# A hybrid RG-LRU and mLSTM block on eight cores: merge groups, gate rows, exponentials and small statistics in other places

### What does this kernel compute?

```python
xn = rms_norm(x, g_pre)
proj = jnp.einsum("bsd,de->bse", xn, w_in)        # r_x r_z m_x m_z m_o m_i m_f gate_r gate_m
# recurrent branch
u = causal_dwconv(r_x, rg_conv_w, rg_conv_b)
h_r = rg_lru(u, headwise(u, rg_w_a) + rg_b_a, headwise(u, rg_w_x) + rg_b_x, rg_lambda)
y_r = h_r * silu(r_z)
# rg_lru: r, i = sigmoid(gates); log_a = -8 * r * softplus(-lam); a = exp(log_a)
#         h = a * h_prev + sqrt(-expm1(2 * log_a)) * (i * u)
# mLSTM branch, 4 heads of 256, chunks of 128
c = silu(causal_dwconv(m_x, ml_conv_w, ml_conv_b))
q, k, v = headwise(c, ml_w_q), headwise(c, ml_w_k) / 16, headwise(m_x, ml_w_v)
h_m = sigmoid(m_o) * mlstm_chunkwise(q, k, v, m_i + ml_b_i, log_sigmoid(m_f + ml_b_f))
y_m = (layer_norm(h_m) * ml_norm_g + ml_skip * c) * silu(m_z)
# merge and output
y = sigmoid(gate_r) * (y_r @ w_branch_r) + sigmoid(gate_m) * (y_m @ w_branch_m)
out = x + rms_norm(y @ w_out, g_post)
```

### What does the change do?

- The 32 merge groups of a tile are spread over all four periods as 10, 10, 9 and 3 (before: 11, 11, 10 and 0). The rings of branch outputs grow from 12 to 14 blocks, paid for by scanning into `ti` instead of `hh`.
- The gate preparation of tiles after the first uses rows of `c32` and `xs` instead of rows of the merge buffers.
- The exponentials of the decay (step RA on ScalarE) become steps RE behind the second and the third chunk, one block each.
- The mean of squares, in the norm and in the output norm, moves from VectorE to GpSimd, ahead of the power that stands there.
- At the start GpSimd issues four weight loads, then converts the gate weights (now loaded in float32 by SyncE) and computes the first powers; the other loads and the diagonals of the convolutions come after them.
- The slots of a group are loaded one by one, each when it is free and at its own place in the order.

```diff
-NYR = 12
-NYM = 12
+NYR = 14
+NYM = 14
@@ gap_steps
-    if h < 3 and t > 0:
+    if t > 0:
         merge = [(k, t - 1, d, 0) for d in range(KC) for k in ("GM", "GR", "BM", "BR")]
-        share = merge[11 * h:11 * h + 11]
-        for gap, n in zip(gaps, ((2, 0, 1, 1, 1, 2, 1, 1, 1, 1), (1, 1, 1, 1, 1, 2, 1, 1, 1, 1),
-                                 (1, 1, 1, 1, 1, 1, 1, 1, 1, 1))[h]):
+        counts = ((1, 0, 1, 1, 1, 2, 1, 1, 1, 1), (1, 1, 1, 1, 1, 1, 1, 1, 1, 1),
+                  (1, 1, 1, 1, 1, 1, 1, 1, 1, 0), (0, 1, 1, 1, 0, 0, 0, 0, 0, 0))
+        done = sum(sum(c) for c in counts[:h])
+        for gap, n in zip(gaps, counts[h]):
             for _ in range(n):
-                gap.append(share.pop(0))
+                gap.append(merge[done])
+                done += 1
@@ period
         yield ("L2", t, h, s - 1)
+        if s < 3:
+            yield ("RE", t, h, s - 1)
         yield from gaps[5 + s]
@@ steps
-    yield ("DM", -1, 3, 0)
-    yield ("DR", -1, 3, 0)
     yield ("X1", 0, 0, 0)
...
         yield ("X3", 0, 0, s)
+    yield ("DM", -1, 3, 0)
+    yield ("DR", -1, 3, 0)
@@ build
-    g_lf, g_B, g_A = trm[0:4, 0, :], y1[0:4, :], trm[0:4, 1, :]
+    def gate_rows(t):
+        if t == 0:
+            return trm[0:4, 0, :], y1[0:4, :], trm[0:4, 1, :]
+        return c32[0:4, 0, :], xs[0:4, :].bitcast(F32), c32[0:4, 1, :]
@@ ring plan
-        waits = []
-        for k in range(slot, slot + w):
-            if held[k] is not None:
-                svs, last_use = held[k]
+        waits = [[] for _ in range(w)]
+        when = []
+        for k in range(w):
+            if held[slot + k] is not None:
+                svs, last_use = held[slot + k]
                 at = max(at, last_use)
-                waits += [sv for sv in svs if sv not in waits]
-        if not first:
-            waits += [STORED[kind, cc] for cc in range(c, c + w)]
-            at = max(at, STORE_STEP[kind, c])
+                waits[k] += svs
+            if not first:
+                waits[k].append(STORED[kind, c + k])
+                at = max(at, STORE_STEP[kind, c])
+            when.append(at)
...
-        LOADS_AT.setdefault((where, first), []).append((st, t, i, s, waits))
+        for k in range(w):
+            where = when[k] + 4 if first and when[k] >= 0 else when[k]
+            assert where < x
+            LOADS_AT.setdefault((where, first), []).append((st, t, i, s, k, waits[k]))
@@ scalar_program
             elif st == "GA":
                 q.wait_ge(pe_if, t + 1)
                 q.wait_ge(v_set, 7)
-                q.wait_ge(v_yT, 8 * t - 8)
+                q.wait_ge(a_cb, 2 * (4 * t - 1) + 2)
+                q.wait_ge(p_scm, 2 * (4 * t - 1) + 2)
@@
-            elif st == "RA":
-                for p in range(2):
-                    m = 2 * g + p
-                    cp = 2 * i + p
-                    q.wait_ge(a_ti, 2 * m + 1)
-                    q.wait_ge(v_hs, 2 * m - 3)
-                    q.act(a_t[:, p, :], tr[:, p, :], AF.Exp, ...).then_inc(a_a, 1)
-                    q.act(a2s[:, p, :], tr[:, p, :], AF.Exp, ...).then_inc(a_a, 1)
+            elif st == "RE":
+                q.wait_ge(a_ti, 2 * n + 1)
+                q.wait_ge(v_hs, 2 * n - 3)
+                q.act(a_t[:, s, :], tr[:, s, :], AF.Exp, ...).then_inc(a_a, 1)
+                q.act(a2s[:, s, :], tr[:, s, :], AF.Exp, ...).then_inc(a_a, 1)
@@ vector_program
-            if st == "X1":
-                q.wait_ge(a_ss, 4 * t + s + 1)
-                q.wait_ge(p_rstd, 4 * t + s - 3)
-                q.ts(ms[:, s:s + 1], ss[:, s:s + 1], 1.0 / D, EPS, ALU.mult, ALU.add).then_inc(v_ms, 1)
@@
-            elif st == "WM":
-                k = 4 * t + i
-                osl = i % 2
-                q.wait_ge(a_ss2, 2 * k + 2)
-                q.wait_ge(p_rs2, k - 1)
-                q.tt(ms2[:, osl:osl + 1], ss2[:, osl, 0:1], ss2[:, osl, 1:2], ALU.add).then_inc(v_m2, 1)
-                q.wait_ge(v_m2, 2 * k + 1)
-                q.ts(ms2[:, osl:osl + 1], ms2[:, osl:osl + 1], 1.0 / D, 4.0 * EPS, ALU.mult, ALU.add).then_inc(v_m2, 1)
@@ gpsimd_program
-        q.wait_ge(p_set, 1)
-        q.dma(wif[:, :, 0:4], wif_d[:, :, 0:4]).then_inc(ld_wif, 16)
-        q.dma(wif[:, :, 32:36], wif_d[:, :, 4:8]).then_inc(ld_wif, 16)
...
+        ahead = LOADS_AT[-1, True]
         q.wait_ge(ld_x[1], 16)
-        for k, ld in enumerate(LOADS_AT[-1, True]):
+        for ld in ahead[:4]:
             first_weights(*ld)
-            if k in small:
-                ...
+        q.wait_ge(p_set, 1)
+        q.wait_ge(ld_wif, 16)
+        q.cp(wif[:, :, 0:4], wif32[:, :, 0:4]).then_inc(p_wif, 1)
+        q.cp(wif[:, :, 32:36], wif32[:, :, 4:8]).then_inc(p_wif, 1)
@@
             if st == "X1":
                 k = 4 * t + s
-                q.wait_ge(v_ms, k + 1)
+                q.wait_ge(a_ss, k + 1)
+                q.ts(ms[:, s:s + 1], ss[:, s:s + 1], 1.0 / D, EPS, ALU.mult, ALU.add).then_inc(p_ms, 1)
+                q.wait_ge(p_ms, k + 1)
                 q.wait_ge(a_xs, k - 3)
                 q.tt(rstd[:, s:s + 1], ms[:, s:s + 1], neghalf[:, 0:1], ALU.pow).then_inc(p_rstd, 1)
+                if k == 3:
+                    ...
+                    for k2, ld in enumerate(ahead[4:]):
+                        first_weights(*ld)
+                        ...
@@
             elif st == "WM":
                 k = 4 * t + i
                 osl = i % 2
-                q.wait_ge(v_m2, 2 * k + 2)
+                q.wait_ge(a_ss2, 2 * k + 2)
+                q.tt(ms2[:, osl:osl + 1], ss2[:, osl, 0:1], ss2[:, osl, 1:2], ALU.add).then_inc(p_m2, 1)
+                q.wait_ge(p_m2, 2 * k + 1)
+                q.ts(ms2[:, osl:osl + 1], ms2[:, osl:osl + 1], 1.0 / D, 4.0 * EPS, ALU.mult, ALU.add).then_inc(p_m2, 1)
+                q.wait_ge(p_m2, 2 * k + 2)
                 q.wait_ge(v_ob, 2 * k - 2)
                 q.tt(rs2[:, osl:osl + 1], ms2[:, osl:osl + 1], neghalf[:, 0:1], ALU.pow).then_inc(p_rs2, 1)
@@ sync_program
         for k in range(4):
             input_rows(k)
+        q.dma(wif32, wif_d).then_inc(ld_wif, 16)
```

More of the change, by code:

```diff
@@ L323, in build @@
     a2s = sb("a2s", [128, 2, T])
-    hh = sb("hh", [128, 2, T])
     tz = sb("tz", [128, 2, T])
@@ L364, in build @@
     wkT = yT[:, 4:8, :].rearrange("p a (b c) -> p (a b) c", b=2)
-    g_lf, g_B, g_A = trm[0:4, 0, :], y1[0:4, :], trm[0:4, 1, :]
+    def gate_rows(t):
+        if t == 0:
+            return trm[0:4, 0, :], y1[0:4, :], trm[0:4, 1, :]
+        return c32[0:4, 0, :], xs[0:4, :].bitcast(F32), c32[0:4, 1, :]
+    wif32 = szm[:, 0, 0:64].rearrange("p (a b) -> p a b", b=8)
     ps = es.enter_context(nc.psum_tensor("ps", [128, 8, 512], F32))
@@ L401, in build @@
         sem(n) for n in ("a_c", "a_cb", "a_mz", "a_q", "a_v", "a_to", "a_C", "a_hn", "a_tf", "a_ss2")]
-    v_set, v_ms, v_xnT, v_gst, v_g, v_gx, v_rh, v_wt, v_rxb, v_u, v_b, v_hs, v_hh, v_yr = [
-        sem(n) for n in ("v_set", "v_ms", "v_xnT", "v_gst", "v_g", "v_gx", "v_rh", "v_wt", "v_rxb", "v_u", "v_b",
+    v_set, v_xnT, v_gst, v_g, v_gx, v_rh, v_wt, v_rxb, v_u, v_b, v_hs, v_hh, v_yr = [
+        sem(n) for n in ("v_set", "v_xnT", "v_gst", "v_g", "v_gx", "v_rh", "v_wt", "v_rxb", "v_u", "v_b",
                          "v_hs", "v_hh", "v_yr")]
@@ L408, in build @@
                          "v_t1", "v_ym")]
-    v_y1, v_y2, v_yT, v_m2, v_ob = [sem(n) for n in ("v_y1", "v_y2", "v_yT", "v_m2", "v_ob")]
-    p_set, p_rstd, p_dgR, p_hoR, p_hiR, p_dgM, p_hoM, p_hiM, p_c0, p_h0, p_scm, p_rs, p_rs2, p_out = [
+    v_y1, v_y2, v_yT, v_ob = [sem(n) for n in ("v_y1", "v_y2", "v_yT", "v_ob")]
+    p_set, p_rstd, p_dgR, p_hoR, p_hiR, p_dgM, p_hoM, p_hiM, p_c0, p_h0, p_scm, p_rs, p_ms, p_m2, p_rs2, p_out, p_wif = [
         sem(n) for n in ("p_set", "p_rstd", "p_dgR", "p_hoR", "p_hiR", "p_dgM", "p_hoM", "p_hiM", "p_c0", "p_h0",
-                         "p_scm", "p_rs", "p_rs2", "p_out")]
+                         "p_scm", "p_rs", "p_ms", "p_m2", "p_rs2", "p_out", "p_wif")]
     ROUND = (0, 1, 2, 3, 6)
@@ L519, in build @@
             STORE_STEP[kind, c] = x
-        where = at + 4 if first and at >= 0 else at
-        assert where < x
-        LOADS_AT.setdefault((where, first), []).append((st, t, i, s, waits))
+        for k in range(w):
+            where = when[k] + 4 if first and when[k] >= 0 else when[k]
+            assert where < x
+            LOADS_AT.setdefault((where, first), []).append((st, t, i, s, k, waits[k]))
     def slot_of(st, t, i, s):
@@ L577, in tensor_program @@
             ns = 4 * g + s
+            g_lf, g_B, g_A = gate_rows(t)
             tsl = slice(s * 128, (s + 1) * 128)
@@ L591, in tensor_program @@
             elif st == "GA":
-                q.wait_ge(ld_wif, 32)
+                q.wait_ge(p_wif, 2)
                 q.wait_ge(v_xnT, 4 * t + 4)
@@ L758, in scalar_program @@
                 q.wait_ge(ld, value)
-                q.wait_ge(v_ms, k - 3)
+                q.wait_ge(p_ms, k - 3)
                 q.wait_ge(a_ss, k)
```

(76 more changed lines are left out.)

### What does the profiler show before the change?

The page is one execution under the profiler, slowest core; times in us unless marked ns, Lnnn a source line. Parts: engine busy times, 40 slices in busy tenths (PEclk is TensorE's granted clock), DMA queues, the critical chain, the costliest instruction groups (busy, mean ns, idle before and its releaser), DMA issues.

```text
span 1740.2 us, 27779 instructions; the slowest of 8 cores (1724.9 to 1740.2 us)
## 1 busy us (share of the span) xinstructions
PE 1552.9 (89%) x8800; PEld 814.6 (47%) x8800; DVE 1052.0 (60%) x2356; ACT 1039.7 (60%) x1725; POOL 471.5 (27%) x1066
## 2 busy tenths in 40 slices
PE   1877799998999889999999989998999989999695
PEld 0444454454455445554455544554455544455342
DVE  1455656665666675666766666566756665666632
ACT  2666656665666755776566666666556665566511
POOL 5333233223222222222411232222312233220202
PEclk9888889998999999999999999999999999999898
DMA  9956548765634354442844345442744337342654
GB/s 150 218 111 150 127 92 194 179 179 170 218 118 137 110 187 158 140 121 77 268 121 133 129 148 193 127 127 85 233 150 144 101 119 223 115 128 83 226 152 145
DMA packets 130632, 260.52 MB, mean 150 GB/s; under 512 B 16312, under 2 KB 16696, under 8 KB 130488
## 3 DMA queue, kind: packets, MB, share of 16 engines
q1 hardware_dynamic: 115784, 235.65, 42.3%
q0 software_dynamic: 14704, 23.09, 9.1%
HBM read 244.02 MB, written 37.75 MB: 162 GB/s over the span
## 4 chain that ended last, share of the span: by engine, by line
PE 59%; DVE 20%; ACT 7%; issue 6%; DMA 4%; POOL 2%; SPq 1%; DVEq 0%; POOLq 0%; ACTq 0%
PE ps L560 57%; DVE s_hh L77 4%; DVE s_a2s L66 2%; DVE s_scm L74 2%; DVE s_Cst L74 2%; DMA s_ring<-wbf 2%; ACT L63 2%; DMA wbf<-s_ring 1%; DVE s_ymT L66 1%; ACT s_a2s L63 1%; DVE s_to_ L74 1%; DMA s_xt<-x 1%; SPq L87 1%; DVE s_hh L74 1%; PE ps L647 1%
## 5 line engine op out<-in xcount | busy, mean ns | idle before, releaser
L560 PE MATMUL ps<-s_xnT,s_ring 128*128 128x512 bf16 x3072 | 709.3, 382 | 6.9 <-DVE s_scm L74 4.9
L560 PEld LDWEIGHTS ps<-s_xnT,s_ring 128*128 128x128 bf16 x3072 | 300.4, 99 | 356.0 <-issue 26.1
L63 ACT ACT_TABLE_LOAD x107 | 137.3, 1283 | 62.2 <-PE ps L560 59.7
L63 ACT ACTIVATE s_trm<-ps 128x512 f32<-128x512 f32 x128 | 75.5, 594 | 147.1 <-PE ps L560 147.1
L560 PE MATMUL ps<-s_ring,s_yT 128*128 128x512 bf16 x512 | 130.0, 410 | 22.6 <-DMA s_ring<-wbf 20.8
L66 POOL TENSOR_TENSOR s_rs<-s_epsv,s_neghalf 128x4 f32<-128x4 f32 x32 | 32.6, 1020 | 401.5 <-DVE s_epsv L74 401.5
L63 ACT ACTIVATE s_hn<-s_to_,s_nmr,s_rs 128x256 bf16<-128x256 f32 x128 | 66.3, 588 | 114.4 <-DVE s_nmr L74 114.4
L74 DVE SCALAR_TENSOR_TENSOR s_hh<-ps,s_hh 128x512 f32<-128x512 f32 x64 | 44.1, 690 | 148.1 <-ACT s_tz L63 148.1
L560 PE MATMUL ps<-s_ring,s_xnT 128*128 128x256 bf16 x1024 | 132.6, 287 | 0.0
L71 POOL TENSOR_SCALAR s_scm<-s_c,s_pv 128x512 f32<-128x512 f32 x64 | 44.3, 692 | 300.2 <-DVE s_ymT L66 300.2
L560 PE MATMUL ps<-s_ymT,s_ring 128*128 128x512 bf16 x512 | 120.9, 379 | 5.0 <-DVE s_scm L74 2.7
(11 more groups left out here) (141 smaller groups left out, 2655.3 us busy)
## 6 DMA issues: line engine op xcount, KB each, us to landing
s_ring<-wbf SPq DMA_DIRECT2D x624, 256.0 KB, 3.2
s_xt<-x SPq DMA_DIRECT2D x63, 512.0 KB, 4.4
s_ring<-wbig POOLq DMA_DIRECT2D x80, 256.0 KB, 7.2
wbf<-s_ring SPq DMA_DIRECT2D x80, 256.0 KB, 5.6
out<-s_xt SPq DMA_DIRECT2D x32, 512.0 KB, 5.7
s_yT<-wqkv POOLq DMA_DIRECT2D x2, 512.0 KB, 15.5
s_obuf<-x SPq DMA_DIRECT2D x1, 512.0 KB, 12.1
s_wv<-wqkv POOLq DMA_DIRECT2D x1, 512.0 KB, 22.0
```

The source lines that it names most:

```text
L63: return self.on(self.eng.activation(out, in_, func, **kw))
L560: return q.on(eng.matmul(out, lhsT, rhs, start=start, stop=stop))
```

### What were the times without the change?

| | before |
|---|---|
| median of 3 runs | 1745.85 us (1743.22 to 1747.26) |
| profiled execution: its own time / its span | 1741.76 us / 1740.2 us |
| TensorE busy | 1552.9 us (89%) |
| VectorE busy | 1052.0 us (60%) |
| ScalarE busy | 1039.7 us (60%) |
| GpSimd busy | 471.5 us (27%) |
| granted TensorE clock, mean of each core | 0.959 to 0.964 |
| DMA, mean | 150 GB/s |

### What happened to the run time?

The kernel now needs 3.7% less time.

| | before | after |
|---|---|---|
| times | 1743.22 to 1750.61 us | 1680.74 and 1681.70 us |
| ratio | 1 | 0.9625, 95% interval 0.9589 to 0.9661 |
| spans of the eight cores, profiled execution | 1724.9 to 1740.2 us | 1648.3 to 1679.1 us |
| TensorE busy | 1552.9 us (89%) | 1535.6 us (91%) |
| granted clock, mean of each core | 0.959 to 0.964 | 0.964 to 0.974 |

The change makes the kernel 3.75% faster, about 65 us. The forecast was 1714 us with a range from 1698 to 1735 us, so the direction held and the size did not. Runs in which one die of the chip ran at a lower clock than the other are left out of all times and ratios here.

A forecast was written before the change was run, and what follows sets the result against it. The prediction took TensorE, busy 89% of the span, to bound the kernel and priced its idle time: 7 + 12 + 9 + 8 + 2 - 6 = 32 us saved, so 1714 us, likely between 1698 and 1735.

The forecast's parts named there:

- the start: Head of the kernel: first power near 22, everything behind it 8.5 us earlier, 1.5 us given back; net 7 us.
- the wait that the merge groups fill: Fourth period: three merge groups stand where TensorE waits 13.8 us for the RY step's product; 12 us taken away.
- the periods they leave: First three periods: each loses a merge group, TensorE has less to do while VectorE's state updates run late; 5 us lost.
- the output weights: Fourth period: slot-by-slot loading ends waits for output weights in four tiles of seven, of 17.4 us in all; 9 us.
- the clock behind them: Matmuls behind output-weight waits run slow, an estimated 4 us a tile; half counted back in four tiles, 8 us.
- the means of squares: Norms: VectorE no longer stands behind ScalarE's squares; worth an estimated 2 us.
- the exponentials: Chunk steps on ScalarE: moving the exponentials there was called neutral.
- the gates' start: Start of the gates: it now waits for the skip product on GpSimd; 1 us lost.

### Why the size was wrong though the direction was right

**What made the kernel faster.** A core works through tiles of four periods. The main cause is the work of three merge groups in the fourth period of each tile, where TensorE waited for VectorE's product of the recurrent branch's scan and its gate (the RY product): with the groups alone put back the kernel took 28 us more (ratio to the kernel before 0.9787 instead of 0.9625). Next come the exponentials in the chunk steps, 17 us (0.9722), and the weight slots loaded one by one, 11 us (0.9686). The means of squares on GpSimd (0.9629 with them put back) and the order at the start (0.9634) make no difference that these runs resolve; the new start alone on the old kernel gains 4.2 us (0.9976, interval 0.9960 to 0.9991). The five costs of taking a part back add to 58 us of 65, and each is known to an estimated 7 to 10 us; the rest lies within that, or in parts that do each other's work.

The forecast was 32 us: 7 for the start, 12 for the wait that the merge groups fill less 5 for the periods they leave, 9 and 8 for the output weights and the clock behind them, 2 for the means of squares, nothing for the exponentials, and less 1 for the gates' start. Two of its steps failed, 21 us short at the merge groups and 17 us short at the exponentials, more than the 33 us by which the sum was short. The start and the output weights, 7 and 17 us in the forecast, measured less, so their misses hid a part of it.

**The term put at nothing: the exponentials, spread over the chunk steps, were called neutral.** They are worth 17 us. The forecast took TensorE to stop mostly at the start and in two places of the fourth period. But the same list of waits of the kernel before, between 217 and 1640 us, holds these three, which stand in the chunk steps:

```profile
PE ps L560 <- DVE s_Cst L74: 14.2, 12, 1.8
...
PE ps L560 <- DVE s_den L66: 10.7, 16, 1.2
PE ps L560 <- DVE s_scm L74: 9.8, 21, 0.9
```

They add to 34.7 us, beside 37.7 us for the output weights and the RY product, and the forecast priced none of them. In the changed kernel they add to 14.8 us (2.1, 7.1 and 5.6); with the exponentials alone put back, they and the wait for ScalarE's cast of the state add to 31.5 us. The cause shows in the timeline of the kernel before, in a third period:

```profile
1172.84 0.81 ACT L63 ACTIVATE s_a_t<-s_tr,s_cvh 128x512 f32<-128x512 f32 x1
1173.56 0.80 ACT L63 ACTIVATE s_a2s<-s_tr,s_cv 128x512 f32<-128x512 f32 x1
...
1174.27 0.80 ACT L63 ACTIVATE s_a_t<-s_tr,s_cvh 128x512 f32<-128x512 f32 x1
...
1174.97 0.80 ACT L63 ACTIVATE s_a2s<-s_tr,s_cv 128x512 f32<-128x512 f32 x1
1175.67 1.04 ACT L63 ACTIVATE s_xs<-s_xt 128x1024 bf16<-128x1024 f32 x1
...
1176.91 0.15 DVE L71 TENSOR_SCALAR s_ms<-s_ss 128x1 f32<-128x1 f32 x1 [3.67 <-ACT s_xs L63]
...
1177.18 0.87 DVE L74 SCALAR_TENSOR_TENSOR s_Cst<-s_Cst,s_dlt,ps 128x2 f32<-128x2 f32 x2
...
1178.10 0.45 PE L560 MATMUL ps<-s_wva,s_kb 128*128 128x2 bf16 x4 [1.76 <-DVE s_Cst L74]
```

Four exponentials hold ScalarE from 1172.84 to 1175.77, the square of the next tile's rows comes behind them, VectorE waits 3.67 us for the square before it may touch the state, and TensorE waits 1.76 us for the state. The waits' names point at VectorE and at the mean that it computes. They name the last link only: with the mean moved to GpSimd and the exponentials left together, TensorE waits 1.71 us in the same place, now for ScalarE's cast of the state. Counted with the merge group that it gave away, the third period then takes 48.4 us (46.65 and 1.73), as in the kernel before (48.31). With the exponentials moved and the mean left on VectorE it takes 44.88 us, against 44.81 in the changed kernel. The clump on ScalarE was the cause, and the link behind it could be either. In the changed kernel the cast comes first and the exponentials 5 us later:

```profile
1124.89 0.72 ACT L63 ACTIVATE s_Cbf<-s_Cst,s_dlt 128x514 bf16<-128x514 f32 x1
...
1130.12 0.81 ACT L63 ACTIVATE s_a_t<-s_tr,s_cvh 128x512 f32<-128x512 f32 x1
```

In the first tile, where no merge groups stand between, taking the exponentials back costs 6.8 us of the 17.6 us by which tile 1 begins earlier.

**The merge groups: right mechanism, far too small a size.** The forecast took 12 us of a 13.8 us wait for the RY product away and then charged 5 us for emptier periods elsewhere, 7 us net; taking the groups back cost 28. Three things were missing. The same wait stands on a second line, that of the transposes (6.5 us in the kernel before), so 20.3 us were there and not 13.8:

```profile
PE ps L647 <- DVE s_hh L74: 6.5, 7, 1.1
```

The charge did not come: against the run with the groups alone put back, the first three periods are shorter by 2.58, 1.48 and 1.81 us, 5.9 us in all, where the three groups take 5.2 us. And the waits in the fourth period pull the clock down behind them, which the forecast counted for the output weights alone. In the kernel before, the fourth period of tile 4, which has both waits, reads, by stretches:

```profile
1010.00:1020.00 10.00, 8.02 (x67) 5.85 (x68) 9.57 (x21) 8.85 (x17) 0.00 (x0) 1.00 0.20 74
1020.00:1030.00 10.00, 7.81 (x48) 4.00 (x46) 8.15 (x21) 6.07 (x16) 3.43 (x3) 1.00 0.49 155
1030.00:1041.00 11.00, 10.89 (x49) 5.82 (x50) 6.25 (x18) 1.99 (x5) 5.24 (x3) 0.69 0.76 261
```

and in the changed kernel, in tile 5, which has neither (its tile 4 still waits for output weights):

```profile
1162.00:1172.00 10.00, 9.64 (x72) 6.38 (x70) 9.40 (x21) 4.75 (x10) 0.00 (x0) 1.00 0.34 84
1172.00:1182.00 10.00, 10.00 (x66) 5.56 (x64) 7.14 (x21) 8.58 (x20) 4.16 (x7) 1.00 0.54 178
1182.00:1192.00 10.00, 10.00 (x56) 5.62 (x57) 5.09 (x18) 4.22 (x8) 4.75 (x5) 1.00 0.63 211
```

TensorE (the first busy figure) is busy 8.0 and 7.8 us of 10 and then runs at a mean clock of 0.69 (the figure behind the five engines); at 9.6 and 10 us of 10 the clock stays 1.00. The wait for the RY product does this without the other: with the groups alone put back, tile 4 has no wait for output weights, and the clock is 0.66 in the 10 us behind the wait for the RY product. The mean clock of such fourth periods is 0.941, and 0.986 where the changed kernel has neither wait. The mean of 0.69 is a mixture of the two levels, 2.4 GHz and 1.2 GHz. The Trainium skill, "TensorE: Matmul & The Clock Gate", Part 1 (the HAM clock gate), says that a gate sets the array's clock to half or full according to how busy it has been recently. By that rule the trace agrees, with 0.69 behind the waits and 1.00 without them.

**The output weights: the right mechanism, half too large.** The step was that slot-by-slot loading helps only where part of the group of four is free early, by the ring's positions in four tiles of seven, for 9 us and 8 us of clock. Those are the tiles without the wait: in the changed kernel it stands in tiles 1, 4 and 7, and with the slots together again in all seven. The size was 17 us forecast for both and 11 measured, with an estimated 8 us either way. Part of the clock that was lost in the kernel before belongs to the wait for the RY product, which the merge groups fill, as the 0.66 shows. And part of what slot-by-slot loading wins in the fourth period comes back in the next tile's first period (47.56 us, against 46.81 with the slots together), where TensorE waits for `mxb`, the input of its convolution: 19.2 us in all, against 7.6.

**The start: earlier than forecast, worth less.** The forecast had the first power near 22 us, everything behind it 8.5 us earlier, and 7 us net. The first power came at 15.55 us and the first projection 15.2 us earlier. The input rows land earlier too, which the forecast did not count: GpSimd waits for them before its first weight load, and this starts at 10.98 instead of 14.06 us. Where the float32 load of the gate weights by SyncE stayed and only the order was put back it starts at 11.85, so the old gate load on GpSimd's queue is the likely reason. But the second gate matrix, issued at 27 us, needs 28.7 us to land, as in the kernel before (28.4 us, issued at 22). There that time was hidden behind the longer start; now TensorE waits 7.4 us for it. The forecast rested on the absence of the cast weights from a list of waits that begins at 217 us, behind most of the first tile, and it looked only at the ring's weights, not at the gate matrices on the same queue. With the new start alone, 15.8 us at the first convolution are 3.3 us at tile 1 and 4.2 us (1.6 to 7.0) at the end.

**The means of squares: forecast 2 us, measured none.** VectorE's 102 us of waits for ScalarE's squares between 217 and 1640 us are gone, but with the means alone put back 85.5 us of them return and the kernel takes the same time: VectorE isn't the bottleneck. Also, the output norm now waits the other way round: VectorE waits 33.4 us for GpSimd's power, against 3.4 us before. The 1 us charged for the gates' start was not tested by itself; between 217 and 1640 us ScalarE shows no wait for the skip product.

### What carries over to other kernels?

Ask of a wait that names a short operation what that operation itself stood behind: here the cause was a clump of four ScalarE instructions two links back, and moving the named link alone hands the wait to another. Sum a wait over all lines that wait for the same tile, and count the clock that the waits cost behind them. Time won at a start that is full of transfers must be followed to the end of the stage: 15.8 us at the first convolution were 3.3 us a tile later. A list of waits that leaves the start out can't say what the start will wait for.

### What did the runs show that was not expected?

Three merge groups, 5.2 us of matmuls, lengthen the fourth period by only 0.8 us (54.17 us without them, 54.93 with them), while the three periods that lose them become 5.9 us shorter (2.58, 1.48 and 1.81). A load of 256 KB takes 3.2 us in the median before and 3.0 us after as a reload on SyncE's queue; the second gate matrix, of the same size, took 28.4 and 28.7 us at the start on GpSimd's queue, with the DMA engines' share at or above 1.0 from 30 to 75 us in both kernels.
